# Down projection of routed experts: from half fp32, half fp32r to fp32r throughout, with the index copies moved to POOL

### What is the reference?

```python
def swiglu(h, wg, wu, wd):
    return (jax.nn.silu(h @ wg) * (h @ wu)) @ wd      # wg, wu: 1024 x 256, wd: 256 x 1024

def routed_moe(h, w_router, router_bias, w_gate, w_up, w_down):
    ...                                               # top-6 experts, tokens sorted by expert, padded to 128
    xb = x_pad[tok_buf].reshape(n_blocks, EXPERT_BLOCK, D)
    def expert_block(args):
        xblk, e = args
        return swiglu(xblk, w_gate[e], w_up[e], w_down[e])
    yb = lax.map(expert_block, (xb, block_e))
    y = jnp.zeros((N + 1, D), jnp.float32).at[tok_buf].add(
        yb.reshape(P, D).astype(jnp.float32) * w_buf[:, None])
    return y[:N].astype(h.dtype)
```

### Which lines change?

The whole down projection runs in three fp32r passes, so the whole matrix is rounded (ACT) and subtracted (DVE), and the plain fp32 copy aT is gone. POOL copies the index column of each of its gathers and scatters itself, right before it. The wait for the scatter that last read a result buffer moves from DVE, ahead of its column copies, to ACT, ahead of the write of the buffer.

```diff
             def gather(i, b):
-                pool.wait_ge(idx_s, i + 1)
+                pool.tensor_copy(idxg[b][:, 0:1], itab[:, bass.ds(i, 1)]).then_inc(gidx_s, 1)
+                pool.wait_ge(gidx_s, i + 1)
                 pool.sem_inc(pool_turn, 1)
...
             def scatter_add(i, b):
+                pool.tensor_copy(idxs[b][:, 0:1], itab[:, bass.ds(i, 1)]).then_inc(sidx_s, 1)
+                pool.wait_ge(sidx_s, i + 1)
                 pool.wait_ge(yw_s, i + 2)
...
             def at_copy(i):
                 act.wait_ge(at_mm, i + 1)
-                act.activation(aT, bank(5)[:, 0:DE].rearrange("p (k n) -> p k n", k=KF), ACT.Copy)
                 act.activation(aTh, bank(5)[:, 0:DE].rearrange("p (k n) -> p k n", k=KF), ACT.Copy).then_inc(aeh_s, 1)
 
             def round_down(e):
                 act.wait_ge(dn_ready, e + 1)
-                act.activation(right(hi_of(e, 2)), right(raw_of(e, 2)), ACT.Copy).then_inc(round_dn, 1)
+                act.activation(hi_of(e, 2), raw_of(e, 2), ACT.Copy).then_inc(round_dn, 1)
...
             def y_of(i, b):
                 act.wait_ge(slot_col, i + 1)
                 act.wait_ge(dn_mm, i + 1)
+                for h in range(2):
+                    act.wait_ge(added[h], 16 * (i + 1))
                 act.activation(yw[b], pair(2), ACT.Copy, scale=wcol[b][:, 0:1]).then_inc(yw_s, 1)
...
-            def slot_columns(i, b):
-                dve.tensor_copy(wcol[b][:, 0:1], wtab[:, bass.ds(i, 1)])
-                dve.tensor_copy(idxs[b][:, 0:1], itab[:, bass.ds(i, 1)]).then_inc(slot_col, 1)
-
-            def gather_column(i, b):
-                dve.wait_ge(gathered[b], 8 * (i - b))
-                dve.tensor_copy(idxg[b][:, 0:1], itab[:, bass.ds(i, 1)]).then_inc(idx_s, 1)
+            def weight_column(i, b):
+                dve.tensor_copy(wcol[b][:, 0:1], wtab[:, bass.ds(i, 1)]).then_inc(slot_col, 1)
...
             def down_rest(e):
                 dve.wait_ge(round_dn, e + 1)
-                dve.tensor_tensor(right(lo_of(e, 2)), right(raw_of(e, 2)), right(hi_of(e, 2)).bitcast(F32), ALU.subtract)\
-                    .then_inc(lo_dn, 1)
+                split_rest(dve, e, 2).then_inc(lo_dn, 1)
...
             def tile(i, odd):
                 act_of(i)
                 xt_rest(i + 1)
-                gather_column(i + AHEAD, 1 - odd)
-                for h in range(2):
-                    dve.wait_ge(added[h], 16 * i)
-                slot_columns(i - 1, 1 - odd)
+                weight_column(i - 1, 1 - odd)
                 rests(i)
                 act_rest(i)
                 next_down_rest(i)
...
             def expert_out(i, e):
                 pe.wait_ge(yw_s, i + 1)
-                pe.wait_ge(dn_ready, e + 1)
-                pe.wait_ge(aeh_s, i + 1)
-                down = raw_of(e, 2).rearrange("p (k n) -> p k n", k=KF)
-                for k in range(KF):
-                    pe.matmul(bank(2), aT[:, k, :], down[:, k, 0:D - DN3], start=(k == 0), stop=(k == KF - 1))
                 pe.wait_ge(lo_dn, e + 1)
                 pe.wait_ge(ael_s, i + 1)
-                for k in range(KF):
-                    ins = passes(bank(3), aTh, aTl, right(hi_of(e, 2))[:, k, :], right(lo_of(e, 2))[:, k, :], k,
-                                 k == 0, k == KF - 1)
-                ins.then_inc(dn_mm, 1)
+                swiglu_out(2, aTh, aTl, hi_of(e, 2), lo_of(e, 2)).then_inc(dn_mm, 1)
```

More of the change, by code:

```diff
@@ L66 @@
 HIS = 2
-DN3 = 512
 SBUF_AT = 16512
@@ L171, in build @@
         aTh, aTl = f32r_tiles("aTh", BIG + TR + XS + 3 * D, KF), f32r_tiles("aTl", BIG + TR + XS + 3 * D + DE, KF)
-        aT = nc.alloc_sbuf_tensor_at("aT", [P, DE], F32, offset=SBUF_AT + 4 * (BIG + 5 * D + 2 * DE))[:, :]\
-            .rearrange("p (k n) -> p k n", k=KF)
         def at(a, n):
@@ L387, in build @@
         idx_s = sem("idx_s")
+        gidx_s = sem("gidx_s")
+        sidx_s = sem("sidx_s")
         gathered = [sem("gathered_even"), sem("gathered_odd")]
@@ L498, in split_rest @@
             return eng.tensor_tensor(lo_of(e, m), raw_of(e, m), hi_of(e, m).bitcast(F32), ALU.subtract)
-        def right(w):
-            return w.rearrange("p (k n) -> p k n", k=KF)[:, :, D - DN3:D]
         def raw_at(m, s):
@@ L811, in _ @@
                 pool.wait_ge(uz_s, 2 + b)
+                pool.wait_ge(idx_s, 1)
                 gather(b, b)
@@ L1385, in tables_c @@
                 dve.wait_ge(route_mm, NT + 3)
-                link(dve.tensor_copy(itab, bank(4)[:, 0:P]))
+                dve.tensor_copy(itab, bank(4)[:, 0:P]).then_inc(idx_s, 1)
                 link(dve.tensor_copy(wtab, bank(4)[:, P:2 * P]))
-                for b in range(2):
-                    dve.tensor_copy(idxg[b][:, 0:1], itab[:, b:b + 1]).then_inc(idx_s, 1)
             def mat_rest(e, m):
@@ L1446, in _ @@
             xt_rest(1)
-            gather_column(2, 0)
-            gather_column(3, 1)
             last = dve.value_load(lasti[0:1, NE - 1:NE], min_val=NE - 1, max_val=MAX_TILES - 1)
@@ L1492, in _ @@
             tiles(dve, tile, last)
-            for h in range(2):
-                dve.wait_ge(added[h], 16 * (last + 1))
-            last_tile(dve, last, slot_columns)
+            last_tile(dve, last, weight_column)
             for g, (t0, t1) in enumerate(LAST_GROUPS):
```

### What did one profiled run look like?

The page is one execution under the profiler, slowest core; times in us unless marked ns, Lnnn a source line. Parts: engine busy times, 40 slices in busy tenths (PEclk is TensorE's granted clock), DMA queues, the critical chain, the costliest instruction groups (busy, mean ns, idle before and its releaser), DMA issues.

```text
span 1439.4 us, 25691 instructions
## 1 busy us (share of the span) xinstructions
PE 1324.5 (92%) x5756; PEld 917.1 (64%) x5757; DVE 899.3 (62%) x1401; ACT 744.9 (52%) x1063; POOL 572.1 (40%) x359
## 2 busy tenths in 40 slices
PE   7999997899998999999999999999999999999950
PEld 2467654445445777777677677777777777777730
DVE  3566666916887646767667675677665456677616
ACT  4200006725334436666667674677655456676623
POOL 1100000013666522646455565455554555556530
PEclk9999999999999999999999999999999999999975
DMA  9944404042221636998999999889998788899855
GB/s 342 305 160 160 149 14 122 1 161 88 89 81 45 234 109 254 347 320 320 326 292 337 318 343 304 274 290 334 332 292 290 205 233 287 279 342 308 269 143 215
DMA packets 94697, 335.16 MB, mean 233 GB/s; under 512 B 24241, under 2 KB 26389, under 8 KB 69828
## 3 DMA queue, kind: packets, MB, share of 16 engines
q1 hardware_dynamic: 55720, 279.39, 51.8%
q0 software_dynamic: 38656, 55.16, 18.0%
q10 hardware_dynamic: 284, 0.16, 0.1%
HBM read 306.64 MB, written 62.32 MB: 256 GB/s over the span
## 4 chain that ended last, share of the span: by engine, by line
PE 54%; DMA 19%; DVE 10%; issue 6%; ACT 4%; POOL 2%; SPq 2%; DVEq 1%; ACTq 0%; POOLq 0%
DMA y_acc<-arena,idxs 14%; PE ps L1730 10%; PE ps L1732 9%; PE ps L1731 9%; PE ps L1589 7%; PE ps L1830 6%; PE ps L1810 3%; PE ps L1683 3%; DMA raw<-in_w_up_dram 3%; DMA arena<-in_w_ada_dram 2%; SPq L558 1%; PE ps L1594 1%; PE ps L1821 1%; POOL arena L766 1%; PE ps L1564 1%
## 5 line engine op out<-in xcount | busy, mean ns | idle before, releaser
L796 POOL DMA_INDIRECT y_acc<-arena,idxs x166 | 293.0, 1765 | 335.3 <-DMA y_acc<-arena,idxs 238.1
L498 DVE TENSOR_TENSOR lo_ring<-raw,hi_gate_up (+1 forms) x128 | 287.6, 2289 | 120.6 <-ACT hi_gate_up L999 82.8
L1730 PE MATMUL ps<-hi_gate_up,xTh 128*128 x664 | 266.3, 401 | 4.8 <-issue 2.6
L999 ACT ACTIVATE hi_gate_up<-raw (+1 forms) x128 | 238.1, 1908 | 62.8 <-issue 35.4
L1732 PE MATMUL ps<-hi_gate_up,xTl 128*128 x664 | 259.9, 391 | 0.0
L1731 PE MATMUL ps<-lo_ring,xTh 128*128 x664 | 259.7, 391 | 0.0
L787 POOL DMA_INDIRECT arena<-h_rows,idxg x86 | 160.4, 1866 | 83.8 <-DVE idxg L1439 53.3
L1830 PE MATMUL ps<-raw,aT 128*128 x332 | 157.9, 598 | 2.6 <-ACT aTh L1059 2.6
L1730 PEld LDWEIGHTS ps<-hi_gate_up,xTh 128*128 128x128 f32 x664 | 125.1, 188 | 34.5 <-issue 10.3
L1731 PEld LDWEIGHTS ps<-lo_ring,xTh 128*128 128x128 f32 x664 | 124.8, 188 | 25.5
L1732 PEld LDWEIGHTS ps<-hi_gate_up,xTl 128*128 128x128 f32 x664 | 124.7, 188 | 24.9
(11 more groups left out here) (254 smaller groups left out, 1917.7 us busy)
## 6 DMA issues: line engine op xcount, KB each, us to landing
raw<-in_w_gate_dram SPq DMA_DIRECT2D x64, 1024.0 KB, 7.0
raw<-in_w_up_dram SPq DMA_DIRECT2D x64, 1024.0 KB, 10.2
raw<-in_w_down_dram SPq DMA_DIRECT2D x64, 1024.0 KB, 9.2
arena<-in_w_ada_dram SPq DMA_DIRECT2D x32, 512.0 KB, 6.4
arena<-in_x_prompt_dram SPq DMA_DIRECT2D x16, 512.0 KB, 7.2
arena<-in_w_ada_dram SPq DMA_DIRECT2D x3, 2048.0 KB, 16.7
x_rows<-arena SPq DMA_DIRECT2D x8, 512.0 KB, 2.9
h_rows<-arena SPq DMA_DIRECT2D x8, 512.0 KB, 2.6
```

The lines of the kernel that those rows point to most:

```text
L498: return eng.tensor_tensor(lo_of(e, m), raw_of(e, m), hi_of(e, m).bitcast(F32), ALU.subtract)
L796: pool.indirect_dma_start(out=y_acc[h], out_offset=bass.IndirectOffsetOnAxis(ap=idxs[b][:, 0:1], axis=0), in_=yw[b][:, HALF[h]], in_offset ...
L999: act.activation(hi_of(e, m), raw_of(e, m), ACT.Copy).then_inc(round_gu, 1)
L1730: pe.matmul(out, at_h[:, k, :], w_h, start=first, stop=False)
```

### What were the times without the change?

| | |
|---|---|
| time, median of 3 runs | 1441.27 us |
| profiled execution | 1441.16 us, span 1439.4 us |
| PE busy | 1324.5 us (92%) |
| DVE busy | 899.3 us (62%) |
| ACT busy | 744.9 us (52%) |
| POOL busy | 572.1 us (40%) |
| chain that ended last | PE 54%, DMA 19% (14% scatters into y_acc), DVE 10%, issue 6%, ACT 4%, POOL 2% |

### What was predicted before the run?

TensorE's tile and the loop of scatters were taken as the limits. 11 us from some 33 TensorE-paced tiles plus 3 us for gathers no longer behind DVE's index copies made 14 us: 1427 us, range 1408 to 1443.

### What happened to the run time?

Slower: a run takes 1.6% more time than it did.

The kernel after takes 1465.18 us (median of 4 runs, 1458.38 to 1472.83), beside 1440.8 us for the kernel before on the same chip: a ratio of 1.0165, 95% interval 1.0134 to 1.0196. It is slower by about 24 us, above the range of the prediction. The profiled execution took 1458.38 us, the fastest of the four.

What follows compares the result with a forecast made beforehand.

Steps and rivals of the forecast that it cites:

- the price of POOL's copies: Column copies move from DVE to POOL, mostly into its waits for landings; no cost for them in the 14 us gain.
- TensorE's saving: Down projection: six fp32r passes, 1.38 us, replace 1.72 us of fp32; 0.34 us per tile, at most 28 us over 83.
- the loop of scatters: POOL, 600 to 1100 us: each half's scatter waits for its predecessor's landing, median 9.4 us; 48.5 tiles of 10.3 us.
- the other 33: Tiles outside the scatter-bound stretch, as between 1100 and 1300 us: the shorter TensorE tile gains 0.34 us each, 11 us.
- It fits a 9.36 us tile, barely: DVE, in a tile that opens an expert: 1.22 us more subtraction brings its work to about 9 us.
- The rival: DVE at 9 us and POOL's copies with waits lengthen the loop 0.2 us in some 70 tiles: 1455 us; slower 0.12.

### Why was the prediction wrong?

The prediction was 1427 us, faster; the kernel took 1465.18 us, 24 us (1.65%) more than before.

**The main cause.** From 560 to 1420 us TensorE's own work on a tile fell from 9.69 to 9.33 us, 29 us over 81 tiles, but its waits between the steps of its tiles grew from 34 to 86 us. Of these 52 us, 30 stand ahead of the transposes of gathered rows, where it waits for POOL's gathers. The rest stands mostly ahead of gate and up (12 us) and of the down projection (9 us), where it waits for operands that ACT and DVE make. The first part is POOL's: its index copies stand right ahead of its gathers and scatters, and copies and transfers alike are held by DVE's subtractions of the expert weights, which read two operands from SBUF and of which the change made one per expert twice as long. With both index copies on ACT, and the rest of the change kept, the kernel took 1.0043 of before in place of 1.0165, 18 us less, and TensorE's waits for gathered rows fell from 30.5 to 9.1 us. With the copies left on POOL and the subtractions reading one operand from PSUM (which makes the subtraction's results other numbers), it took 0.9966: POOL's two copies fell from 1.24 and 0.88 us to 0.72 and 0.20 us, its gathers from 1.72 to 1.08 us, and the same waits to 5.3 us. Those 29 us are what the holds cost the changed kernel, and not only what the change added: the kernel before has holds too (its gathers took 1.91 us), and what a PSUM operand would give it was not run.

**The step that failed: the price of POOL's copies.** The prediction moved two column copies of DVE to POOL "mostly into time in which it waits for landings anyway", and its sum has no term for them. It put them beside the wait without asking where in POOL's order they stand. The gather's copy stands after both scatters, right ahead of a transfer that TensorE needs: copy 1.24 us (0.67 us of it after the scatter ahead has ended), then 0.84 us until its own semaphore released the gather; the scatter's copy took 0.88 us. With the copies on POOL and the wait for landings on ACT, but the old matmuls, rounding and subtraction, the kernel took 1.0080 of before and TensorE waited 29 us for gathered rows, where before it was 0.7 us. Two such copies per tile that nothing reads, added to the kernel before, brought it to 1.0111.

**The size of TensorE's saving was right.** An unhindered tile went from 9.69 to 9.33 us, against 9.70 and 9.36 predicted; over 81 tiles this is 29 us.

**What kept it from the time was named wrongly.** The prediction said that the loop of scatters, each of which waits for the one before it to land, would eat the saving in some 50 tiles, and that the other 33 would keep 11 us. With two sets of accumulators (one of them left out of the output), so that a scatter waits for the one two tiles back, a three-pass kernel gained only 8 us (1445.5 to 1437.8 us, both with the index columns on ACT), and with the half fp32 projection and two sets the time was still lower (1433.8 us). What eats it, as far as the runs show, is the work that feeds TensorE. With the passes alone changed, and no work added on ACT or DVE (the left half computed with the right half's weights), the time stayed (1.0011): TensorE waited 47 us ahead of the down projection, where before it was 2 us; 37 us are its waits for DVE's rest of the activations (what rounding to fp32r leaves over). The fp32 half had hidden that wait, since it needed ACT's copy only.

**"It fits a 9.36 us tile, barely" did not hold.** The prediction summed DVE's work in a tile that opens an expert to about 9 us. The longer rounding and subtraction alone, with TensorE's matmuls as before, took 1.0072 of before; TensorE then waited 29 us ahead of gate and up in place of 14.5. A sum of busy times of 9 us says nothing of the waits that an engine working in order has between them: the rounding that a subtraction needs comes from ACT, and what TensorE needs next stands behind it.

**The rival was the nearer one.** The prediction's way to the other side, 1455 us by DVE's load and POOL's copies, had the two causes and too small a price, since it gave both together 0.2 us in each of some 70 tiles. The prediction gave a slower kernel a chance of 0.12.

**A better version.** With both index copies on ACT, the down subtraction spread over DVE's next tile, and ACT's and DVE's orders changed so that the activations come between the two weight matrices, the three passes take 1436.6 us, 0.9972 (0.9949 to 0.9994) of before. In the stretch with the lightest load a tile then takes 100 x 46 / 492 = 9.35 us, all that the passes can give. Elsewhere TensorE still waits 43 us ahead of gate and up, part of it for DVE's rest of the rows (28.7 us). Whether the remainder of that comes from DVE's amount of work or from the transfers at 0.9 to 0.98 of the DMA engines' time was not separated. How much of the price of the longer subtraction is its hold on POOL's transfers was tested only together with POOL's copies.

### What carries over to other kernels?

A small copy costs what the engine that takes it over pays, at the place in that engine's order: look up what the other engines do at that time, and what stands behind it. Here POOL's copies and indirect transfers were held until DVE's subtraction of two SBUF tensors had ended, up to 2.3 us at a time; index columns on ACT took 18 us off, one operand from PSUM 29 us.

Before shortening an engine's step, ask what that step hides: here 1.72 us of fp32 matmul covered the last operand of the passes behind it. And engines that each work in order have to be ordered, not summed.

### What did the runs show of the hardware?

POOL's copies waited for the end of the DVE subtraction beside them: a scatter's copy took 0.20 us alone and up to 2.23 us beside one. Issuing a gather took 1.08 us alone, and where a subtraction held it, it ended 0.95 to 0.98 us after the subtraction (34 gathers); the means are 1.72 us with the change and 1.08 us with the PSUM operand, for a scatter 1.96 and 1.57 us. The Trainium skill (SBUF — State Buffer, SBUF: two separate sides) says that whichever of the two starts first gets the ports and the other is held. The trace agrees on POOL's side: each held copy came to its turn while the subtraction was running. In the tile shown above the copy's record starts first (644.68 us, against 644.90 us for the subtraction), but the scatter ahead of it runs until 645.24 us. DVE's whole subtractions of the gate and up weights took 2.29 us with and without the copies on POOL.

A wait of TensorE can cost more than its length. At 790 us in the kernel after, it stood 2.16 us for a gather, and then ran part of the next stretch at the lower of its two clocks, 1.2 GHz. TensorE's timeline, then the windows around it:

```profile
790.54 1.46 PE L1796 MATMUL ps<-ident,arena 128*128 128x128 f32 x8 [2.16 <-DMA arena<-h_rows,idxg]
```

```profile
780.00:790.00 10.00, 7.89 (x35) 6.02 (x33) 7.27 (x7) 6.66 (x6) 5.83 (x4) 1.00 0.99 306
790.00:801.80 11.80, 11.26 (x49) 9.44 (x50) 9.14 (x8) 8.83 (x9) 7.98 (x6) 0.86 0.97 325
```

A granted clock of 0.86 over 11.8 us is about 3.3 us at half speed, some 1.7 us lost. Not every wait does it: after a longer one, 2.39 us at 888 us in the same trace, the granted clock stayed at 1.00.

```profile
887.94 1.09 PE L1796 MATMUL ps<-ident,arena 128*128 128x128 f32 x8 [2.39 <-DMA arena<-h_rows,idxg]
```

```profile
887.90:899.70 11.80, 11.20 (x57) 9.42 (x58) 9.07 (x8) 7.18 (x9) 9.71 (x7) 1.00 0.90 251
```

The kernel before shows 1.00 in every 100 us from 500 to 1300 us, the kernel after 0.97 or 0.98 in three of them: by the same reckoning, 7 us of stretches at full speed lost (0.03 + 0.02 + 0.02 of 100 us each). These are among the waits of the tables.

A record of POOL can start before the one ahead of it ends: each gather's copy starts 0.55 to 0.58 us under the scatter's record, so its 0.77 us without a subtraction beside it are 0.20 us of its own, as for a scatter's copy.
